# Experts in five row classes instead of two, widest first, in a hybrid decoder layer with a mixture of experts

**Trace summary.** One profiled execution on the slowest core, in us unless ns is written; L12 is line 12 of the kernel. 1 busy time (PEld: TensorE's weight loads), 2 busy tenths in 40 slices (PEclk: granted clock), 3 DMA queues, 4 the chain that ended last, 5 costly groups with the idle time before them and its releaser, 6 DMA issues. The chain is left out here.

```text
span 2147.8 us, 39951 instructions
## 1 busy us (share of the span) xinstructions
PE 2032.7 (95%) x13163; PEld 1777.1 (83%) x13163; DVE 1139.8 (53%) x3359; ACT 788.3 (37%) x1548; POOL 610.2 (28%) x995
## 2 busy tenths in 40 slices
PE   7889999999999889999899899999999999999992
PEld 7768889888988778887687699999998998888881
DVE  5834664565365543232567666666655555555544
ACT  4322553454244431111453044343433333333334
POOL 7145555100022300000101044444443343333330
PEclk9999999999999999999999899999999999999996
DMA  5422132111334321110441699999999999999985
GB/s 163 128 55 68 46 85 74 55 50 47 108 97 135 101 59 49 40 48 0 163 143 60 261 344 359 348 357 351 357 303 307 307 302 310 314 300 292 315 273 179
DMA packets 183465, 394.69 MB, mean 184 GB/s; under 512 B 27514, under 2 KB 122366, under 8 KB 157782
## 3 DMA queue, kind: packets, MB, share of 16 engines
q1 hardware_dynamic: 155568, 317.52, 40.9%
q0 software_dynamic: 27648, 76.06, 16.3%
q10 hardware_dynamic: 166, 0.05, 0.0%
HBM read 335.79 MB, written 66.68 MB: 187 GB/s over the span
## 5 line engine op out<-in xcount | busy, mean ns | idle before, releaser
L2564 PE MATMUL ps_gu<-xe,w_raw 128*128 128x160 f32 (+1 forms) x4224 | 559.8, 294 | 0.0
L2564 PEld LDWEIGHTS ps_gu<-xe,w_raw 128*128 128x128 f32 x4224 | 547.3, 197 | 0.1
L2658 DVE TENSOR_TENSOR w_lo<-w_raw,w_hi 128x1024 fp32r<-128x1024 f32 x132 | 155.6, 1219 | 76.0 <-ACT w_hi L2608 75.9
L2608 ACT ACTIVATE w_hi<-w_raw 128x1024 fp32r<-128x1024 f32 x132 | 132.0, 1048 | 156.5 <-DMA w_raw<-in_exp_w_down 156.5
L2523 POOL DMA_INDIRECT scr_acc<-y_main,out_idx x66 | 105.1, 1592 | 232.0 <-ACT y_main L2634 227.1
L1140 ACT ACTIVATE w_raw_first<-w_raw_first,o_stage 128x128 f32<-128x128 f32 (+1 forms) x192 | 86.3, 450 | 200.2 <-DVE o_stage L1088 199.3
L2520 POOL DMA_INDIRECT scr_acc<-y_rest,out_idx x38 | 61.0, 1605 | 260.7 <-ACT y_rest L2631 260.7
L2634 ACT ACTIVATE y_main<-ps_ye,gate 128x512 f32<-128x512 f32 x132 | 90.9, 688 | 113.2 <-PE ps_ye L91 113.2
L2614 ACT ACTIVATE xe<-ps_gu 128x512 f32<-128x512 f32 x66 | 39.4, 597 | 232.2 <-PE ps_gu L2547 232.2
L1791 POOL DMA_INDIRECT x_rest<-scr_x,idx x66 | 114.1, 1728 | 20.1 <-issue 20.1
L1821 DVE TENSOR_TENSOR e_idx_f<-ps_xt,e_neg_slot 128x2 f32<-128x2 f32 x64 | 10.2, 159 | 191.1 <-PE ps_xt L1812 191.0
(11 more groups left out here) (445 smaller groups left out, 4822.2 us busy)
## 6 DMA issues: line engine op xcount, KB each, us to landing
w_raw<-in_exp_w_gate SPq DMA_DIRECT2D x66, 1024.0 KB, 8.1
w_raw<-in_exp_w_up SPq DMA_DIRECT2D x66, 1024.0 KB, 7.3
w_raw<-in_exp_w_down SPq DMA_DIRECT2D x66, 1024.0 KB, 8.1
w_raw_first<-in_w_in SPq DMA_DIRECT2D x24, 512.0 KB, 4.6
v_w_raw<-in_w_in SPq DMA_DIRECT2D x48, 256.0 KB, 2.8
merged<-in_x SPq DMA_DIRECT2D x14, 512.0 KB, 4.7
scr_att<-o_stage SPq DMA_DIRECT2D x16, 264.0 KB, 2.9
att_prev<-scr_att SPq DMA_DIRECT2D x16, 264.0 KB, 3.5
```

What stands on the lines that cost most here:

```text
L2564: ins = pe.matmul(ps_gu[:, 2 * w + c, 0:width], w3(raw[j][w])[:, k, c:2 * P:2], xT[:, k, 0:width], start=(k == 0), stop=(k == KD - 1))
L2608: act.activation(piece_of(hi[j], piece), piece_of(raw[j][DOWN], piece), ACT.Copy).then_inc(hi_made, 1)
L2658: tt(piece_of(lo[j], piece), piece_of(raw[j][DOWN], piece), piece_of(hi[j], piece).bitcast(F32), ALU.subtract).then_inc(lo_made, 1)
```

**Timings so far.**

| what | value |
|---|---|
| median of 3 runs | 2147.75 us (2147.33 to 2148.74) |
| the profiled execution | 2149.54 us, its span 2147.8 us |
| TensorE matmul (PE) busy | 2032.7 us, 95% |
| weight load (PEld) busy | 1777.1 us, 83% |
| VectorE / ScalarE / GpSimd busy | 53% / 37% / 28% |
| moved by DMA | 394.69 MB, 184 GB/s over the span |
| expert weights | 66 loads each of gate, up and down, 1024 KB each |

**Task.**

```python
def swiglu(x, w_gate, w_up, w_down):
    return (jax.nn.silu(x @ w_gate) * (x @ w_up)) @ w_down

def moe_ffn(x, router_w, router_bias, w_gate, w_up, w_down, sh_gate, sh_up, sh_down):
    ...
    scores = jax.nn.sigmoid((x2 @ router_w).astype(jnp.float32))
    sel = scores + router_bias.astype(jnp.float32)
    ...                                             # 8 experts of each token, from its best 4 of 8 groups
    gates = gates / jnp.sum(gates, axis=-1, keepdims=True) * ROUTED_SCALE
    ...                                             # tokens sorted by expert, in blocks
    def expert_block(acc, blk):
        e, rows, g = blk
        yb = swiglu(x2[rows], w_gate[e], w_up[e], w_down[e])
        return acc.at[rows].add(yb * g[:, None].astype(x2.dtype)), None
    routed, _ = lax.scan(expert_block, jnp.zeros_like(x2), ...)
    return (routed + swiglu(x2, sh_gate, sh_up, sh_down)).reshape(B, L, D)
```

**Patch.** Items are sorted into five classes by rows: up to 160, 144, 128, 112 and 96. Every engine has one loop for each class, widest first, and the last pair runs at 96. A remainder beyond 160 rows counts to the widest class where it has more than 96 rows, else to the narrowest. A class of at most 128 rows has no rest gather, rest transposes or second half of `select` and `sums`; its matmuls, copies, gather and scatter are cut to the class's rows; the main gather leaves out rows beyond the last token. The table's places come from ranks within classes, and each class is given at least one pair (the last one at least two, of which one is the pair behind the loops). Cut to its core:

```diff
+WIDTHS = (CAP, 144, P, 112, 96)
...
-    def gather(self, pool, n, j):
+    def gather(self, pool, n, j, width):
...
+        rows = min(width, P)
+        pool.indirect_dma_start(out=self.x_main[j][0:rows, :], out_offset=None, in_=self.x_rows[0],
+                                in_offset=bass.IndirectOffsetOnAxis(ap=self.idx[j][0:rows, 0:1], axis=0),
+                                bounds_check=L - 1, oob_is_err=False).then_inc(self.gathered[j], 16)
+        if width > P:
+            pool.indirect_dma_start(out=self.x_rest[j], out_offset=None, in_=self.x_rows[1],
...
-            ins = dve.tensor_scalar(self.sel[:, s, :], self.slots[:, :], self.place[:, s:s + 1], None, ALU.is_equal)
+            slots = 2 * P if width > P else P
+            ins = dve.tensor_scalar(self.sel[:, s, 0:slots], self.slots[:, 0:slots], self.place[:, s:s + 1], None, ALU.is_equal)
...
-        for s in range(NT):
+        for s in range(NT if width > P else 0):
             ins = pe.matmul(ps[:, 8:14], self.sel[:, s, P:2 * P], self.info[:, s, :], start=(s == 0), stop=(s == NT - 1))
...
+                ch(ts(pairs[:, :], upto[:, :], 0.5, 0.25, ALU.mult, ALU.add))
...
+                for n in range(1, NC):
+                    ch.do(dve.scalar_tensor_tensor(out=pairs[:, n:n + 1], in0=pairs[:, n - 1:n], scalar=2.0 if n == last else 1.0,
+                                                   in1=pairs[:, n:n + 1], op0=ALU.add, op1=ALU.max))
...
-                for w in (DOWN, GATE, UP) if full is None else (GATE, UP, DOWN):
+                for w in (GATE, UP, DOWN) if width > P else (DOWN, GATE, UP):
...
-                    for c in range(2):
-                        ins = pe.transpose(ps_t[:, P * c:P * c + P], x_rest[j][:, P * c:P * c + P], ident[:, :])
-                    ins.then_inc(turned, 1)
+                    if width > P:
+                        pe.wait_ge(it.rest_gathered[j], 16 * uses)
+                        for c in range(2):
+                            ins = pe.transpose(ps_t[:, P * c:P * c + P], x_rest[j][:, P * c:P * c + P], ident[:, :])
+                        ins.then_inc(rest_turned, 1)
...
-                            ins = mm3(pe, ps_y[:, half, :], h_hi[:, c, :], h_lo[:, c, :],
+                            ins = mm3(pe, ps_y[0:rows, half, :], h_hi[:, c, 0:rows], h_lo[:, c, 0:rows],
...
-                with pe.Fori(0, few) as i:
-                    for j in range(2):
-                        turn(2 * i + j, j, None, True, True, i)
-                with pe.Fori(0, more) as i:
-                    for j in range(2):
-                        turn(2 * (few + i) + j, j, i, True, True, few + i)
-                turn(2 * (few + more), 0, more, True, False, few + more)
-                turn(2 * (few + more) + 1, 1, more, False, False, few + more)
+                kinds, rest_pairs, pairs = classes(pe)
+                for width, first, end in kinds:
+                    with pe.Fori(first, end) as i:
+                        for j in range(2):
+                            turn(2 * i + j, j, width, True, True, i, rest_pairs)
+                turn(2 * pairs, 0, WIDTHS[-1], True, False, pairs, rest_pairs)
+                turn(2 * pairs + 1, 1, WIDTHS[-1], False, False, pairs, rest_pairs)
```

More of the change, by code:

```diff
@@ L1885, in project_and_route @@
         NX = (L - 1) // CAP
-        over, place, first = a.sb("rt_over", [NE, NX]), a.sb("rt_place", [NE, NX]), a.sb("rt_first", [NE, 2])
+        over, big, place = a.sb("rt_over", [NE, NX]), a.sb("rt_big", [NE, NX]), a.sb("rt_place", [NE, NX])
+        NC = len(WIDTHS)
+        at_most, kind, where, piece_n = a.sb("rt_at_most", [NE, NC + 1]), a.sb("rt_kind", [NE, NC + 2]), a.sb("rt_where", [NE, NC + 3]), a.sb("rt_piece", [NE, NX])
         onehot = w_raw[0:NE, 0, 0:(NX + 1) * P].rearrange("p (j n) -> p j n", j=NX + 1)
         base_w = a.sb("rt_base_w", [NE, NX + 1, P])
-        small = a.sb("rt_small", [P, 5])
+        sizes, upto, pairs = (a.sb("rt_" + n, [P, NC]) for n in ("sizes", "upto", "pairs"))
         zero = a.sb("rt_zero", [P, D // 4])
@@ L2119, in _ @@
                 pe.wait_ge(over_ready, 1)
[L2120 to L2121 removed]
+                pe.matmul(ps_cnt[0:NE, 8:8 + NC + 2], trif[:, :], kind[:, :], start=True, stop=True)
+                pe.matmul(ps_cnt[:, 16:16 + NC + 2], onesf[:, :], kind[:, :], start=True, stop=True).then_inc(place_done, 1)
                 gate_up(3)
@@ L2348, in _ @@
                 dve.wait_ge(place_done, 1)
[L2349 to L2369, removed]
+                rank, total = ps_cnt[0:NE, 8:8 + NC + 2], ps_cnt[:, 16:16 + NC + 2]
@@ new lines, in _ @@
+                ch.do(tt(where[:, 0:NC], upto[0:NE, :], sizes[0:NE, :], ALU.subtract))
+                ch(ts(pairs[:, :], pairs[:, :], ROUND, -ROUND, ALU.add, ALU.add))
+                ch.do(tt(where[:, NC + 1:NC + 2], where[:, last:NC], total[0:NE, last:NC], ALU.add))
+                ch(tt(where[:, 0:NC], where[:, 0:NC], rank[:, 0:NC], ALU.add))
+                ch(tt(where[:, NC + 1:NC + 2], where[:, NC + 1:NC + 2], rank[:, NC + 1:NC + 2], ALU.add))
+                ch.do(dve.tensor_copy(where[:, NC:NC + 1], total[0:NE, 0:1]))
@@ new lines, in _ @@
+                ch(tt(where[:, NC:NC + 1], where[:, NC:NC + 1], rank[:, NC:NC + 1], ALU.add))
+                ch(ts(pairs[:, 0:1], pairs[:, 0:1], 1.0, 0.0, ALU.max, ALU.add))
+                ch.do(tt(where[:, 0:NC], where[:, 0:NC], kind[:, 0:NC], ALU.mult))
+                ch(tt(where[:, NC:NC + 1], where[:, NC:NC + 1], where[:, NC + 1:NC + 2], ALU.subtract))
+                ch.do(dve.tensor_reduce(where[:, NC + 2:NC + 3], where[:, 0:NC], AX.X, ALU.add))
+                for n in range(1, NC):
+                    ch.do(dve.scalar_tensor_tensor(out=pairs[:, n:n + 1], in0=pairs[:, n - 1:n], scalar=2.0 if n == last else 1.0,
+                                                   in1=pairs[:, n:n + 1], op0=ALU.add, op1=ALU.max))
@@ new lines, in _ @@
+                ch.do(ts(place[:, :], piece_n[:, :], where[:, NC:NC + 1], None, ALU.add))
+                ch(tt(place[:, :], place[:, :], big[:, :], ALU.mult))
+                ch(dve.tensor_copy(it.loops[0:1, 0:last], pairs[0:1, 0:last]))
+                ch.do(ts(it.loops[0:1, last:NC], pairs[0:1, last:NC], -1.0, 0.0, ALU.add, ALU.add))
+                ch(ts(place[:, :], place[:, :], where[:, NC + 1:NC + 2], None, ALU.add))
+                ch(ts(it.item_base[:, P:ITEMS], slot_n[:, 0:ITEMS - P], 0.0, EMPTY, ALU.mult, ALU.add))
@@ L2459, in experts, with rows_piece, rest_piece, classes @@
         piece_of = lambda t, piece: t[:, 1024 * piece:1024 * piece + 1024]
[L2461 to L2472, removed]
+        def rows_piece(b, rows):
+            return xT[:, 4 * b:4 * b + 4, 0:rows], ps_gu[:, b, :].rearrange("p (k t) -> p k t", k=4)[:, :, 0:rows]
+        def rest_piece(width):
+            return (xT[:, :, P:width].rearrange("p (q c) t -> p c q t", c=2),
+                    ps_t[:, 0:2 * P].rearrange("p (c q t) -> p c q t", c=2, q=4)[:, :, :, 0:width - P])
+        RESTS = [width for width in WIDTHS if width > P]
+        def classes(eng):
+            end = [eng.value_load(it.loops[0:1, n:n + 1], min_val=n + 1, max_val=70) for n in range(len(WIDTHS))]
+            return [(width, end[n - 1] if n else 0, end[n]) for n, width in enumerate(WIDTHS)], end[len(RESTS) - 1], end[-1]
         with nc.Block() as block:
@@ L2488, in load @@
                         sp.dma_start(raw[j][w].unsqueeze(1), src[w][:, bass.ds(e, 1), :]).then_inc(ld[j][w], 16)
-                few, more = counts(sp)
-                with sp.Fori(1, few + 1) as i:
-                    for j in range(2):
-                        load(2 * i + j, j, None)
-                with sp.Fori(1, more + 1) as i:
-                    for j in range(2):
-                        load(2 * (few + i) + j, j, i - 1)
+                kinds, rest_pairs, pairs = classes(sp)
+                for width, first, end in kinds:
+                    with sp.Fori(first, end) as i:
+                        for j in range(2):
+                            load(2 * (i + 1) + j, j, width)
                 for name, row in (("gain", io["ln2_g"]), ("shift", io["ln2_b"])):
                     sp.dma_start(ln2[name][:, :], row.broadcast_to((P, D))).then_inc(ln2["loaded"], 16)
-                last_out = [sp.snap(16 * (few + more + 1)), sp.snap(16 * more + 16)]
                 for j in range(2):
-                    sp.wait_ge(scattered[j], last_out[0])
-                    sp.wait_ge(rest_out[j], last_out[1])
+                    sp.wait_ge(rest_out[j], 16 * rest_pairs)
+                for j in range(2):
+                    sp.wait_ge(scattered[j], 16 * (pairs + 1))
                 norm.load(sp)
@@ L2509, in hold, with turn @@
                     it.hold(pool, sem, value)
-                def turn(n, j, full, ahead2, pair):
+                def turn(n, j, width, ahead2, pair, rests):
+                    rows = min(width, P)
                     if ahead2:
```

(134 more changed lines are left out.)

90 lines of the change are left out of this document (52 added, 38 removed).

**Estimate beforehand.** The prediction took TensorE to bound the expert turns with DMA directly behind; gains of 10, 12 and 5 us less 4 us of cost made 23 us less, 2125 us, range 2105 to 2148.

**Effect.** New time over old: 0.9842, so faster.

The changed kernel took 2116.70 us (median of 4 runs, 2114.22 to 2119.23) against 2148.24 us (2147.33 to 2153.68) for the kernel before beside it: a ratio of 0.9842, 95% interval 0.9826 to 0.9857. The profiled execution took 2118.44 us, its span 2116.7 us, 31.1 us shorter than the span before.

What follows compares the result with a forecast made beforehand.

Steps and rivals of the forecast that it cites:

- The sum: Whole kernel: gains of 10, 12 and 5 us on the expert turns against 4 us of cost, 23 us less, 2125 us.
- The bound of the narrow turns: Expert turns of at most 128 rows: TensorE bounds with DMA directly behind, share 1.02, so 0.35 us on 28 turns.
- What the ten instructions cost: Turns of at most 128 rows: two x_rest transposes 0.39 us, eight second-half matmuls 0.34 us, about 0.7 us of TensorE.
- the halving: Turns of at most 128 rows: DMA is full, so 0.35 us counted of about 0.7 us TensorE saving, 10 us.
- 144 columns: Gate and up matmuls at 144 columns: about 9 ns times 64, 0.6 us a turn, 22 turns guessed, 12 us.
- 112 and 96 columns: Gate and up matmuls at these widths: next to nothing on TensorE, weight loads being busy 119 of 122 ns.
- Remainders and the last pair: Expert turns: these leave the widest class, two turns at 2.5 us each, 5 us gained.
- The cost: Longer table computation and three more loop entries, estimated at 4 us against the gain.
- The way to the other side: One more pair of empty turns, over 11 us each: 2147 us, or 2157 with DMA holding narrow turns; slower 0.13.

**Why the prediction held, and where its terms were off.**

The main cause, as measured: TensorE bounded the expert turns, all but some slow ones of the class of 144 rows, and the change took work from its stream. Fewer columns in the 24 turns of that class gave 13.2 us; with those turns put back to 160 columns the kernel took 2130.3 us in place of 2116.7 us, and the stretch from the first to the last scatter of expert rows, one of which ends each turn, took 13.5 us more. Two transposes and eight matmuls fewer in the 28 turns of at most 128 rows gave most of 12.4 us; with these instructions alone put back, on TensorE only, a 128-row turn went from 11.45 us to the 11.87 us of before, and the 30 narrow turns (two remainders are now among them) took 10.1 us more. Two turns that left the widest class gave 6.1 us by the turn lengths.

- **The sum.** Forecast 2125 us in a range of 2105 to 2148, measured 2116.7: 31 us gained where 23 were forecast. By the turn lengths the terms of the gain were 12.4, 13.2 and 6.1 us for 10, 12 and 5, and the cost about 1 us for 4. A narrow turn, taken as 12.0 us from a count of matmuls, was 11.87 us by its scatters.
- **The bound of the narrow turns.** This step failed. The prediction held DMA to be directly behind TensorE there, since its share was 1.02, and so counted half of the TensorE time saved. TensorE's saving came through whole: the share stayed at 1.02 to 1.03 while turns went from 11.87 to 11.45 us and the rate from 356 to 364 GB/s. With 128 rows put back into the 112-row turns, they took 11.45 us for 11.40, so the cut rows were not what held them. The trace before gave a sign of it. In its narrow turns, at a share of 1.02, all waits for transfers came to 0.8 us between 1250 and 1450 us, and ScalarE's split of the down weights never waited for them. In its wide turns, at 0.96, where these weights are loaded last of the three and not first, the split waited for 140.9 us in 470. The first row is of the narrow turns, the second of the wide ones; at the end stands the idle time before the group and what ended it:

```profile
L2608 ACT ACTIVATE w_hi<-w_raw 128x1024 fp32r<-128x1024 f32 x39 | 38.9, 1046 | 0.0
...
L2608 ACT ACTIVATE w_hi<-w_raw 128x1024 fp32r<-128x1024 f32 x65 | 65.2, 1050 | 140.9 <-DMA w_raw<-in_exp_w_down 140.9
```

- **What the ten instructions cost.** These are the two transposes of the rest rows and the eight one-hot matmuls on the second slot half. Forecast 0.73 us a turn from busy time divided by count, measured 0.42. In a short group that quotient holds the tail of the last instruction too. Where the next instruction starts tells the price: the eight transposes and the down matmul behind them started 1.01 us apart with the two rest transposes between (1346.09 and 1347.10 us) and 0.79 us apart without, the one-hot matmuls and the next gate matmul 0.42 us apart with both halves and 0.21 us with one: 0.43 us together. That error and the halving nearly cancelled, by luck: forecast 0.35 us a turn, 10 us; measured 12.4 us.

The timeline of TensorE in a narrow turn, before:

```profile
1346.09 1.04 PE L2547 MATMUL ps_gu<-ident,x_main 128*128 128x128 f32 x8
1346.96 0.38 PE L2550 MATMUL ps_xt<-ident,x_rest 128*128 128x128 f32 x2
1347.10 0.48 PE L89 MATMUL ps_ye<-w_hi,e_h_hi 128*128 128x512 f32 x1
...
1349.92 0.35 PE L1810 MATMUL ps_xt<-e_info,e_sel 128*128 128x6 bf16 x8
1350.13 0.34 PE L1812 MATMUL ps_xt<-e_info,e_sel 128*128 128x6 bf16 x8
1350.34 2.37 PE L2564 MATMUL ps_gu<-xe,w_raw 128*128 128x128 f32 x18
```

and after:

```profile
1834.34 1.04 PE L2579 MATMUL ps_gu<-ident,x_main 128*128 128x128 f32 x8
1835.13 0.48 PE L90 MATMUL ps_ye<-w_hi,e_h_hi 128*128 128x512 f32 x1
...
1837.95 0.36 PE L1816 MATMUL ps_xt<-e_info,e_sel 128*128 128x6 bf16 x8
1838.16 4.01 PE L2600 MATMUL ps_gu<-xe,w_raw 128*128 128x128 f32 x32
```

- **144 columns.** Forecast 9 ns a matmul, by a straight line from 140 ns at 160 columns to 122 ns at 128; measured 13.4 ns, for the line is bent: 139.8, 126.4, 121.6, 121.4 and 122.0 ns at 160, 144, 128, 112 and 96 columns. A turn in which nothing came late gained 64 times 13.4 ns, 0.86 us, and went from the 14.24 us of a 160-row turn to 13.38 us. Of that 0.36 us a turn was given back on average: in some of the shorter turns the down weights of the next item came late, ScalarE and VectorE stood at their split, and the hidden rows waited behind. With half the down weights loaded in these turns they took 13.41 us on average, beside 13.69 us for the changed kernel on the same chip. The net 0.55 us was near the forecast 0.56 by luck, as two errors cancel: a column cost too low, and late weights that the prediction left out; the count of such turns was guessed at 22 and was 24.
- **112 and 96 columns** were forecast to give TensorE next to nothing, and did: with both classes at 128 rows a turn of the 112 class took 11.45 us for 11.40. The reason given, that weight loads were busy for 119 of a matmul's 122 ns, is not shown: the same quotient is 136 ns at 160 columns, for loads of the same size. The Trainium skill, "TensorE: Matmul & The Clock Gate", section "LDWEIGHTS (loading the stationary operand)", puts a weight load down to its number of columns alone, 107 ns for 128 of them by its formula, an estimate. No run here shows that figure or changes the number of the weights' columns in these matmuls. What the trace shows is the floor, 121 to 122 ns a matmul from 128 columns down to 96; that the weight load and no other fixed cost sets it was not isolated.
- **Remainders and the last pair.** Forecast were two turns that leave the widest class, at 2.5 us each, 5 us; by the turn lengths it was 3.1 us each, 6.1 us. With the remainders put back into the widest class, its turns went from 12 to 14 and those of the last class from 6 to 4; the two wide turns cost 5.3 us more than the two narrow ones, and the stretch grew by 2.7 to 5.4 us, depending on the profile of the changed kernel it is set against.
- **The cost.** Forecast 4 us for table and loop entries; measured about 1 us. The longer table computation cost nothing: from the copy of the experts' row counts to the finished item table it took 18.87 us before and 18.84 us after. The loop bounds were ready 1.4 us later, but both kernels wait for TensorE in front of the item table. From there to the first scatter it took 51.84 us before and 54.99 us after, of which 2.4 us is the first turn's own width. That leaves 0.8 us, and 1.2 us on average over the seven profiles of the changed kernel and its variants. Ahead of the row counts these seven differ by 6.7 us. No price of a loop entry shows: the turn at the entry of the 112 class took 11.43 us, between turns of 11.44 and 11.38 us. The counts and the item table, in the kernel before and then in the changed one:

```profile
1174.13 0.14 DVE L2337 COPY rt_cnt<-ps_wo 64x1 f32<-64x1 f32 x1
1193.00 0.28 DVE L2376 CAST item_e<-ps_wo 1x128 int32<-1x128 f32 x1 [0.62 <-PE ps_wo L2127]
...
1175.60 0.14 DVE L2349 COPY rt_cnt<-ps_wo 64x1 f32<-64x1 f32 x1
1194.44 0.28 DVE L2403 CAST item_e<-ps_wo 1x128 int32<-1x128 f32 x1 [0.62 <-PE ps_wo L2139]
```

- **The way to the other side**, a further pair of empty turns, did not come about: 66 turns before and after.

**What to carry to other kernels.**

A full DMA share does not say that DMA bounds: here turns went from 11.87 to 11.45 us at a share of 1.02. Look at which engines wait for a transfer, and for how long. Where none does, count the whole saving of the busy engine; where one does, though the busy engine does not idle yet, ask whether shorter turns will make it, as they did in the 144 class. Price instructions of a short group by the start of what follows them, not by busy time over count. Where a matmul has a weight load of its own, measure its spacing at two or three widths before taking a line: beyond the bend narrower classes give next to nothing, as the 112 class did here, whose turns took 11.45 us at 128 rows and 11.40 us at 112.

**What the runs showed that had not been expected.**

The DMA share stood at 0.98 to 1.03 over turns in which it moved anything from 303 to 364 GB/s, and twelve megabytes fewer in the 144 class (24 times half a megabyte) took the share there only to 0.91 to 0.93 while the slow turns went away: in this kernel the share says little of how much room is left. Float32 gate and up matmuls kept to the same 121 to 122 ns from 128 columns down to 96.
